# Reordering the start of a two-block kernel: another staging buffer for one modulation chunk, and later weight splitting

### What does this kernel compute?

```python
mod = c_act @ w_ada[l] + b_ada[l]            # c_act = silu(c), one row of 1024; w_ada is 1024 x 6144
sh1, sc1, ga1, sh2, sc2, ga2 = [m[:, None, :] for m in jnp.split(mod, 6, axis=-1)]
h = rmsnorm(x, g_attn[l]) * (1.0 + sc1) + sh1
proj = h @ w_in[l]                           # 1024 x 2632
qa, ka, va, qb, ckv, qi, ki, wi = jnp.split(proj, offsets, axis=-1)
...                                          # dilated attention, top-k sparse attention, FFN
...                                          # second block: convolution and linear recurrence
```

### What was edited?

Five edits, all in the stretch before weight chunk 4:

1. ScalarE copies the inverse deviation (`tmp[3]`, `s_rs`) before its first row copy instead of behind it.
2. The q = 1 high pieces of weight chunks 1 and 2 are made behind `act_hi` of slice 1 instead of ahead of it.
3. The q = 1 low piece of weight chunk 2 moves from GpSimd to VectorE, behind `act_lo` of slice 1.
4. `w_hi` of weight chunk 3 is no longer made behind slice 4, but by the general `hi_part` behind slice 7, ahead of ScalarE's first copy of a finished tile; GpSimd's `w_lo` follows it.
5. Modulation chunk 7 is staged in buffer 5 instead of 0, chunks 8 to 15 in buffers 0, 1, 2, 3, 0, 1, 2, 3 instead of 1, 2, 0, 3, 1, 2, 0, 3, and VectorE does four steps of them behind each of slices 3 to 7 instead of 4, 5, 5 behind slices 5 to 7.

```diff
-ADA_STEPS = {5: 4, 6: 5, 7: 5}
+ADA_STEPS = {3: 4, 4: 4, 5: 4, 6: 4, 7: 4}
-ADA_BUF = [5, 7, 0, 1, 2, 5, 7, 0] + [1, 2, 0, 3, 1, 2, 0, 3] + [0, 2, 3, 9]
+ADA_BUF = [5, 7, 0, 1, 2, 5, 7, 5] + [n % 4 for n in range(ADA_ATT - ADA_FIRST)] + [0, 2, 3, 9]
...
             first_lo_part(2, 0, 3)
             first_lo_part(1, 1, 5)
-            first_lo_part(2, 1, 6)
...
-            FIRST_LO = (((s_flov, 1), (s_flov, 3)), ((s_flov, 2), (s_flop, 2)), ((s_flop, 1), (s_flop, 3)))
+            FIRST_LO = (((s_flov, 1), (s_flov, 3)), ((s_flov, 2), (s_flop, 2)), ((s_flop, 1), (s_flov, 4)))
...
+            act.wait_ge(s_spread, 1)
+            nc.scalar.activation(tmp[3][:], bank[4][:], ACT.Copy).then_inc(s_rs, 1)
...
                 if k == 0:
-                    act.wait_ge(s_spread, 1)
-                    nc.scalar.activation(tmp[3][:], bank[4][:], ACT.Copy).then_inc(s_rs, 1)
                     for c in range(FIRST_CHUNKS):
                         first_hi_part(c, 0)
-                elif k == 1:
-                    first_hi_part(1, 1)
-                    first_hi_part(2, 1)
                 act.wait_ge(s_mod1, 2 * k + 2)
                 act.wait_ge(s_u, k + 1)
                 nc.scalar.activation(act_hi[:, k, :], tmp[k % 2][:], ACT.Identity, bias=modc(SH1 + k)).then_inc(s_ahi, 1)
                 if k == 0:
                     first_hi_part(0, 1)
-                elif k == 3:
-                    nc.scalar.activation(nothing[:, 4:5], eps[:, 0:1], ACT.Copy).then_inc(s_hi, FIRST_CHUNKS)
-                elif k == 4:
-                    act.wait_ge(s_stage[1], 16)
-                    nc.scalar.activation(w_hi[1][:], w_stage[1][:], ACT.Copy).then_inc(s_hi, 1)
+                elif k == 1:
+                    first_hi_part(1, 1)
+                    first_hi_part(2, 1)
+            act.wait_ge(s_lo, FIRST_CHUNKS)
+            nc.scalar.activation(nothing[:, 4:5], eps[:, 0:1], ACT.Copy).then_inc(s_hi, FIRST_CHUNKS)
...
                 if n == 0:
+                    hi_part(FIRST_CHUNKS, 1, 1)
                     take(n, False, qiT[:, 1, :], whole).then_inc(s_free, 1)
...
+                elif k == 1:
+                    first_lo_part(2, 1, 6)
                 elif k == 2:
-                    dve.wait_ge(s_flov, 3)
-                    dve.wait_ge(s_flop, 3)
+                    dve.wait_ge(s_flov, 4)
+                    dve.wait_ge(s_flop, 2)
                     V.memset(nothing[:, 6:7], 0.0).then_inc(s_lo, FIRST_CHUNKS)
```

### Where does the old version spend its time?

One profiled execution on the slowest core, in us unless ns is written; L12 is line 12 of the kernel. 1 busy time (PEld: TensorE's weight loads), 2 busy tenths in 40 slices (PEclk: granted clock), 3 DMA queues, 4 the chain that ended last, 5 costly groups with the idle time before them and its releaser, 6 DMA issues.

```text
span 1053.3 us, 13972 instructions
## 1 busy us (share of the span) xinstructions
PE 1032.9 (98%) x5154; PEld 832.3 (79%) x5154; DVE 670.5 (64%) x1275; ACT 432.0 (41%) x602; POOL 477.6 (45%) x178
## 2 busy tenths in 40 slices
PE   7899999999999999999999999999999999999997
PEld 5577788667888888888888888888887777888886
DVE  5265899776877332332347223499999999986322
ACT  3333333885344222211222332443535878362232
POOL 0224344673335344353443435347674766633340
PEclk9899999999999999999999999999999999999999
DMA  9737222130323433334345232224322222323212
GB/s 367 311 137 284 81 81 80 42 161 1 120 81 155 164 119 128 151 128 180 130 188 192 80 110 77 88 106 125 114 81 80 80 80 86 115 80 105 95 40 80
DMA packets 23042, 129.13 MB, mean 123 GB/s; under 512 B 3280, under 2 KB 5584, under 8 KB 8912
## 3 DMA queue, kind: packets, MB, share of 16 engines
q1 hardware_dynamic: 22560, 127.61, 32.9%
q10 hardware_dynamic: 432, 0.86, 0.2%
HBM read 126.36 MB, written 2.10 MB: 122 GB/s over the span
## 4 chain that ended last, share of the span: by engine, by line
PE 94%; DMA 2%; ACT 1%; DVE 1%; POOL 1%; SPq 1%; issue 0%; DVEq 0%; ACTq 0%
PE bank L731 23%; PE bank L733 22%; PE bank L732 22%; PE bank L1039 2%; PE bank L901 2%; PE bank L1068 2%; DMA first_stage<-in_w_in 2%; PE bank L1295 1%; PE bank L1297 1%; PE bank L1296 1%; PE bank L1253 1%; PE bank L940 1%; PE bank L943 1%; POOL w_lo L601 1%; PE bank L944 1%; PE bank L919 1%
## 5 line engine op out<-in xcount | busy, mean ns | idle before, releaser
L601 POOL TENSOR_TENSOR w_lo<-w_stage,w_hi 128x2048 fp32r<-128x2048 f32 x77 | 368.1, 4780 | 486.8 <-ACT w_hi L1366 469.7
L731 PE MATMUL bank<-act_hi,w_hi 128*128 128x512 f32 x816 | 322.7, 395 | 0.1
L733 PE MATMUL bank<-act_hi,w_lo 128*128 128x512 f32 x816 | 317.6, 389 | 0.0
L732 PE MATMUL bank<-act_lo,w_hi 128*128 128x512 f32 x816 | 317.6, 389 | 0.0
L1366 ACT ACTIVATE w_hi<-w_stage 128x2048 fp32r<-128x2048 f32 x77 | 147.4, 1914 | 233.0 <-PE bank L733 212.1
L731 PEld LDWEIGHTS bank<-act_hi,w_hi 128*128 128x128 f32 x816 | 153.2, 188 | 37.8 <-issue 4.7
L732 PEld LDWEIGHTS bank<-act_lo,w_hi 128*128 128x128 f32 x816 | 153.3, 188 | 32.3 <-issue 1.4
L733 PEld LDWEIGHTS bank<-act_hi,w_lo 128*128 128x128 f32 x816 | 153.2, 188 | 32.3
L2299 DVE SCALAR_TENSOR_TENSOR bank<-v_pad,small_tables,bank 128x512 f32<-128x512 f32 x208 | 138.2, 747 | 0.0
L731 PE MATMUL bank<-ff_hi,w_hi 128*128 128x512 f32 x176 | 69.8, 396 | 0.0
L733 PE MATMUL bank<-ff_hi,w_lo 128*128 128x512 f32 x176 | 69.0, 392 | 0.0
(11 more groups left out here) (365 smaller groups left out, 1705.4 us busy)
## 6 DMA issues: line engine op xcount, KB each, us to landing
w_stage<-in_w_in SPq DMA_DIRECT2D x28, 1024.0 KB, 4.8
w_stage<-in_w_gu SPq DMA_DIRECT2D x22, 1024.0 KB, 4.8
ada_stage<-in_w_ada SPq DMA_DIRECT2D x20, 1024.0 KB, 9.0
w_stage<-in_w_out SPq DMA_DIRECT2D x12, 1024.0 KB, 5.0
ada_stage<-in_mod_w SPq DMA_DIRECT2D x12, 1024.0 KB, 4.8
w_stage<-in_w_down SPq DMA_DIRECT2D x8, 1024.0 KB, 4.9
late_stage<-in_w_ada SPq DMA_DIRECT2D x4, 1024.0 KB, 8.0
w_stage<-in_pw_w SPq DMA_DIRECT2D x4, 1024.0 KB, 4.7
```

The costliest lines, as they stand in the source:

```text
L601: nc.gpsimd.tensor_tensor(w_lo[b][:], w_stage[b][:], w_hi[b][:].bitcast(F32), ALU.subtract).then_inc(s_lo, 1)
L731: pe.matmul(dst, wh, rhs_hi(k), start=(first and k == 0), stop=False)
L732: pe.matmul(dst, wh, rhs_lo(k), start=False, stop=False)
L733: mm = pe.matmul(dst, wl, rhs_hi(k), start=False, stop=(last and k == n_k - 1))
```

### How fast was the old version?

| quantity | value |
|---|---|
| median of three executions | 1055.1 us (1054.56 to 1055.33) |
| profiled execution, its own time | 1055.1 us |
| profiled execution, span | 1053.3 us |
| TensorE busy | 1032.9 us, 98% of the span |
| VectorE, ScalarE, GpSimd busy | 670.5, 432.0, 477.6 us |
| granted TensorE clock, mean | 0.993 of full |
| chain that ended last | 94% TensorE, 2% DMA |

### What was predicted before the run?

TensorE was taken as the bound, passing on one for one what it loses before weight chunk 4. Terms 11.5 + 5.4 + 3.0 = 19.9, then 1053.3 + 19.9 + 1.8 = 1075.0 us; range 1067 to 1081.

### Did it help?

Run time went up by 1.6%.

| quantity | before | changed |
|---|---|---|
| median (four executions each) | 1054.9 us (1054.56 to 1055.33) | 1071.8 us (1071.70 to 1072.27) |
| profiled execution, its own time | 1055.1 us | 1072.4 us |
| profiled execution, span | 1053.3 us | 1070.3 us |
| TensorE busy | 1032.9 us, 98% | 1035.9 us, 97% |
| granted TensorE clock, mean | 0.993 | 0.987 |

The changed kernel is slower: 1.0161 times the time before (95% interval 1.0143 to 1.0178), that is +16.8 us, where +19.9 was forecast.

The account below looks back on a forecast made before the run.

Parts of the forecast that it names:

- the two holes: TensorE waits before slice 4 (13.9 us, for modulation chunk 8) and before weight chunk 3 (5.4 us, split too late).
- Step 1: Start of TensorE's work: slice 1 comes earlier, `ada_rows(5)` at 46.23 in place of 51.07, gain 4.84 us.
- The hole of 1.5 us left the clock up: Before slice 2: the remaining TensorE hole of some 2 us, below 3.3, keeps the clock at 1.00.
- that rival: Before slice 2: the remaining 2 us hole also brings the clock down, +3 us, 1078 us; chance 10%.
- Step 2: Before slice 4: VectorE waits for modulation chunk 8, landing at 57.7; TensorE loses 13.9 us, slice 4 at 61.1.
- Steps 3 and 5: Behind the holes before slice 4 and weight chunk 3: the clock falls, 3.0 us lost each time.
- the upper bound of 3.9: Slice 4's round: most the half clock could cost, 8.4 us at matmuls taking 1.84 times as long.
- Steps 4 and 5: Slice 5 gains 0.55 us without GpSimd work; weight chunk 3, split too late, waits 5.4 us plus 3.0 of clock.
- The clock stays up: Rival: no clock fall at one or both holes, before slice 4 and weight chunk 3; 1072 or 1069 us; 10%.
- VectorE's wait alone: Rival: only the wait before slice 4 costs, weight chunk 3's `w_hi` and `w_lo` being covered; 1066.6 us; 3%.
- only the chunk 3 wait: Rival: modulation chunk 8 is there when VectorE asks, leaving the wait before weight chunk 3; +3.0, 1058 us; 3%.
- Faster: Rival: both new waits, before slice 4 and weight chunk 3, vanish behind the early slice 1; -5.4, 1049.7 us; 2%.

Follow-up runs that it names:

- the repetition: The changed kernel run once more, nothing altered, on another chip beside the kernel with TensorE kept busy: 1073.2 us, ratio 1.0177.
- first kernel of the last pair: Kernel before, with high pieces of weight chunks 1 and 2 behind row copy 2 and both low pieces on VectorE: 1046.1 us.

### Why the prediction came out as it did

The direction, the two holes and their causes were as forecast; three sizes were not, and one judgment on the clock was wrong. Times at TensorE, in us, as shifts against the kernel before:

| step of the prediction | forecast | measured | difference |
|---|---|---|---|
| 1: `ada_rows(5)` | 46.23 (-4.84) | 45.94 (-5.13) | -0.3 |
| 2: chunk 8 lands | 57.7 | 56.8 | -0.9 |
| 2: slice 4 | 61.1 (+9.1) | 60.14 (+8.1) | -1.0 |
| 3: slice 5 | 70.5 (+12.0) | 68.55 (+10.1) | -1.9 |
| 4: weight chunk 3 without its wait | 85.2 (+11.5) | 83.28 (+9.55) | -1.9 |
| 5: weight chunk 3 | 90.6 (+16.9) | 88.75 (+15.0) | -1.9 |
| 5: with the clock | +19.9 | +17.0 | -2.9 |

(83.28 is worked out: the last matmul of the first tiles is at 83.05, and the next would follow 0.23 behind it.)

**Step 1, where it goes.** The end chosen for VectorE's low piece held: it took 3.75 us for 1.76 of work, and ended at 32.80, forecast 33.0. The next operation started at 32.72, and here lies the 0.3. It shows best in the repetition, where the clock stayed up: slice 2 at 34.69 (forecast 35.05), and a round of 5.38 us as forecast, its two gaps included. In the first trace the fallen clock made slice 2 0.6 us later and took the gaps out of its round (4.86 us).

**The hole of 1.5 us left the clock up: wrong.** I kept it at 1.00 on the ground that 1.5 to 2 us are less than 3.3, and gave the contrary 10% and +3 us. Of the nine traces with edits 1 to 3 and thus with this short hole (0.97 to 2.10 us), it fell in five (the changed kernel, the one without edit 4, the one with the old buffers and new steps, the one with buffer 2, the one with TensorE kept busy) and stayed up in four (the repetition, the kernels without edit 5, with edits 1 to 3 alone, with the old steps). Edits 2 and 3 without edit 1 have a wait of 2.68 us there, and the clock fell. So the premise of that rival was right in half of the traces, but its price was not: it is at most 0.07 us in the changed kernel and not 3, since with the clock up TensorE waits 1.2 us in the next round anyway. A wait shorter than one known to bring the clock down is not a safe one.

**Step 2, the landing.** 0.3 us of it came with step 1, and 0.6 from the DMA itself: chunk 8 was 8.9 us under way where the third of the series in the earlier trace rows had 9.5. The place in the series was the right thing to read: the three loads issued within 0.9 us took 4.8, 6.9 and 8.9 us, about 2 more for each. The steps and `act_hi` behind it took 3.32, forecast 3.4.

**Steps 3 and 5, the clock: the term that was mis-sized.** Twice 3.0 us was forecast, and 2.06 (7.44 against the 5.38 of the round with its start gap) and 1.97 (88.75 to 96.19 for the first tile of weight chunk 3, 7.44, against 73.73 to 79.20, 5.47, in the trace of before) came. That is 2.0 of the 2.9 us (the upper bound of 3.9 in the prediction is 3.8 by its own figures). I took the price from one fall, whose half clock lasted 8.4 us from the first matmul on the earlier trace rows. It lasted 5.3 and 3.9 us here, 7.35 in the kernel without edit 4 behind an equal hole, and between 2.9 and 4.2 behind the wait for `w_lo` in the five other traces that have it and let TensorE stand still. The first tile of weight chunk 3 took 6.94 to 7.55 us in these and the changed kernel's, 1.5 to 2.1 above 5.47. How long it lasts isn't set by the length of the wait: the longer wait here had the shorter tail than the 4.88 us of before. The direct measurement agrees: with TensorE busy in both holes the time was 3.9 us less by the medians, and 3.6 to 4.4 less in the two executions with the highest clock, 1.8 to 2.2 for each hole.

The page "TensorE: Matmul & The Clock Gate" of the Trainium skill, section "What's actually happening", says of the slow matmuls at a kernel's start that their number is run-variable: the same kernel measures 6, 11 or 14. The falls here lie behind waits in the middle of a kernel, and show a like spread, 2.9 to 8.6 us at half clock. Read so, a price taken from a single fall is one draw of several.

From the rows alone, a tail of some 5 us at half the clock, the mean of those seen, costs 2.3 us: matmuls come 0.43 us apart instead of 0.23, so 5 us hold the work of 2.7.

**Steps 4 and 5, where they go.** From slice 5 to the end of the first tiles the prediction had 14.7 us, and 14.73 came. The wait for `w_lo` was 5.4 by the sum of its chain, and 5.32 in the trace: ScalarE at 82.14, GpSimd at 84.20 for 4.51. Both held because every link was a duration that stood in the rows.

**The other rivals.** "The clock stays up" did not happen at either large hole. "VectorE's wait alone" and "only the chunk 3 wait" describe the kernels without edit 4 and without edit 5, whose prices there were 1065.8 (forecast of the rival 1066.6) and 1057.1 (1058). "Faster" is edits 1 to 3 alone, 1050.0, forecast 1049.7; that sum also counted 0.55 us for a slice 5 without GpSimd, which this kernel doesn't have (it still waits 0.53 and 0.28 us there), so the near match comes of two differences that offset each other, as step 1 gave 0.3 us more.

**VectorE under GpSimd.** The rule on which step 1 chose its end now has three more rows: 3.75 us for 1.76, 3.92 for 0.75, 3.33 for 0.16, each ending behind a GpSimd subtraction that had started ahead of it. The trace of the kernel before held a row nearer to the case than the 128x1 scale: `act_lo` of slice 1, at 29.77, took 2.04 us where the later ones take 0.75, and ended 0.55 us behind GpSimd's 31.26. Most of the operation's own time lies behind GpSimd's end, and 31.26 + 1.76 is the 33.0 of step 1. The Trainium skill, "SBUF — State Buffer", section "Who interferes with whom", says that the shared pair of ports is an exclusive lock and that issue order decides who waits; the rows agree: in the changed kernel GpSimd ends at 31.18 (27.72 and 3.46), and the VectorE operation of 1.76 us ends 1.62 behind that.

**What stays open.** What decides whether the clock falls behind a wait of 1.5 to 2.7 us, and when it comes back. The runs show both outcomes for one program, so no single trace settles it; in the changed kernel the first fall is worth at most 0.07 us. The repetition of the changed kernel had a median 1.4 us above the first set on another chip, with the mean clock of its executions between 0.985 and 0.988; the traced one (1072.4 us) isn't one of the longer ones, so where these lost it isn't shown.

### What carries over to other kernels?

A staging buffer's number is a wait, and it belongs to the queue, not to the load: before giving a load another buffer, list everything that the issuing engine has queued behind it, and ask which of those is wanted first. The same on the consumer's side: work that can wait (the steps of chunk 8) must not stand ahead of work that can't (the next slice) on an engine that runs in order, unless its input is there in every case; the halves alone cost 0.8 and 2.6 us here, both together 14.7. Moving a ready operation ahead of one that waits for a load, on the other hand, brought 4.6 us with edits 2 and 3 and 10.2 in the end, with the subtractions moved to VectorE.

### What did the runs show of the hardware that I had not expected?

- The granted clock went to 0.50 behind waits of TensorE of only 1.5 to 2.7 us, and for one program in one execution and not in another (1.51 and 1.58 us, changed kernel and its repetition). Matmuls that come later at half clock can use up waits that would have been there at the full one: the fall at 31.4 us made slice 2 0.6 us later, but `ada_rows(4)` 0.07 at most.
- Once TensorE works again behind a wait of over 3 us, the time at half clock was between 2.9 us (at 82.90, chunk 7 in buffer 2) and 8.6 us (kernel before), and a longer wait did not make it longer. A tile or round of 5.4 us at the full clock took 7.44 in both cases of the changed kernel.
- A 128x1 operation on VectorE with two inputs in SBUF, 0.16 us elsewhere, took 3.33 us under a GpSimd subtraction (44.77, first kernel of the last pair).
- SP's issue of one 1 MB load took 0.33 to 0.5 us in most rows and 1.07 in one (41.54, chunk 7 in buffer 2).
